# Down projection of a two-layer decoder step: three of four column pairs with the tokens divided 512 and 32 in place of 272 and 272

## The diff under test

For the first three pairs the halves are gone. `down_whole` takes the weights of a block once through, and for each tile of the hidden width and each column tile makes three matmuls on the 512 prompt tokens and three on the 32 sample tokens. `post_whole` squares and copies the whole pair after its last block, where `post_half` did so by halves, and VectorE adds the squares in one instruction. The last pair and all other stages are as before.

```diff
+                def down_whole(n):
+                    pair, k0, nk = DOWN[n]
+                    g, pos, ends = pair % 2, DOWN0 + n, k0 + nk == FT
+                    s = slot_of(pos)
...
+                    pe.wait_ge(w_hi_made[s], split_count(l, pos, 0))
+                    pe.wait_ge(w_lo_made[s], split_count(l, pos, 0))
+                    for i in range(nk):
+                        k = k0 + i
+                        hi, lo = from_f(k)
+                        for ct in range(2):
+                            wh, wl = (w[s][:, i, P * ct:P * ct + P] for w in (w_hi, w_lo))
+                            for out, t in ((ps[:, 4 * g + ct, :], slice(0, SEQ)),
+                                           (ps[:, 4 * g + 2 + ct, 0:NS], slice(SEQ, T))):
+                                pe.matmul(out, wh, hi[:, t], start=(k == 0), stop=False)
+                                pe.matmul(out, wl, hi[:, t], start=False, stop=False)
+                                mm = pe.matmul(out, wh, lo[:, t], start=False, stop=(k == FT - 1))
+                    mm.then_inc(w_used[s], 1)
                 for n in range(N_DOWN - DOWN_TAIL):
-                    for half in range(2):
-                        down_half(n, half)
+                    down_whole(n)
...
+                def post_whole(pair, gain, pos):
+
+                    g = pair % 2
+                    pair_done(act, l, 1, wide_done, 0, pos)
...
+                    rest = ps[:, 4 * g + 2:4 * g + 4, 0:NS]
+                    act.activation(room[:, :, 0:SEQ], ps[:, 4 * g:4 * g + 2, :], ACT.Square)
+                    act.activation(room[:, :, SEQ:T], rest, ACT.Square).then_inc(post_sq.sem, 2)
+                    for ct in range(2):
+                        k = 2 * pair + ct
+                        act.activation(y[:, k, 0:SEQ], ps[:, 4 * g + ct, :], ACT.Copy,
+                                       scale=gain_of(l, gain, k)).then_inc(y_made.sem, 1)
+                        act.activation(y[:, k, SEQ:T], rest[:, ct, :], ACT.Copy,
+                                       scale=gain_of(l, gain, k)).then_inc(y_made.sem, 1)
...
                     if k0 + nk == FT and pair < 3:
-                        for half in range(2):
-                            post_half(1, pair, G_POST_FFN, DOWN0 + n, half)
+                        post_whole(pair, G_POST_FFN, DOWN0 + n)
...
-                    if k0 + nk == FT:
-                        for half in range(2) if pair in (1, 2) else ():
-                            post_add(1, pair, half)
+                    if k0 + nk == FT and pair in (1, 2):
+                        after(post_sq, post_squares(1, pair, 1))
+                        if pair == 2:
+                            after(post_acc, post_order(1, 1, 1))
+                        vec.tensor_tensor(acc[:], acc[:], E[0][:], ALU.add).then_inc(post_acc.sem, 2)
```

More of the change, by code:

```diff
@@ L333, in build @@
         win_done, win_out = signal("win_done", N_WIN // 2), signal("win_out", N_WIN)
-        wide_done = signal("wide_done", 8)
+        wide_done = signal("wide_done", 5)
         gate_done, gate_out = signal("gate_done", SEVEN_FROM), signal("gate_out", 2 * SEVEN_FROM)
@@ L1021, in down_half @@
                         pe.wait_ge(y_made.sem, y_made.at(l, 16 + 2 * (2 * pair + half) + 2))
[L1022 to L1026, removed]
                     ends = k0 + nk == FT
@@ L1029, in down_half @@
                               wide_done if ends else None, after_two=after_two)
+                def down_whole(n):
+                    pair, k0, nk = DOWN[n]
+                    g, pos, ends = pair % 2, DOWN0 + n, k0 + nk == FT
+                    s = slot_of(pos)
+                    if k0 == 0:
+                        pe.wait_ge(y_made.sem, y_made.at(l, 16 + 4 * pair + 4))
+                        if pair < 2:
+                            pe.wait_ge(act_took.sem, act_took_at(l, PAIRS - SEVEN_FROM - 1, g, 4))
+                            pe.wait_ge(vec_took.sem, vec_took_at(l, PAIRS - SEVEN_FROM - 1, g, 3))
+                    if pair == 0:
+                        after(f_lo_made, (k0 + nk) // 2)
+                    pe.wait_ge(w_hi_made[s], split_count(l, pos, 0))
[11 more added lines that the diff above has]
+                    mm.then_inc(w_used[s], 1)
                 for n in range(N_DOWN - DOWN_TAIL):
-                    for half in range(2):
-                        down_half(n, half)
+                    down_whole(n)
                 for half in range(2):
@@ L1109, in post_half @@
                     group = pair % 2
-                    pair_done(act, l, half, wide_done, 4 * norm + pair + 1, pos)
+                    pair_done(act, l, half, wide_done, pair + 1 if norm == 0 else 5, pos)
                     if pair >= 2:
@@ L1118, in post_half @@
                         act.activation(y[:, k, cols(half)], ps[:, 4 * group + 2 * half + ct, 0:H2], ACT.Copy,
+                                       scale=gain_of(l, gain, k)).then_inc(y_made.sem, 1)
[4 more added lines that the diff above has]
+                        after(post_acc, post_order(1, 1, 1))
+                    room = acc if pair == 0 else E[0]
+                    rest = ps[:, 4 * g + 2:4 * g + 4, 0:NS]
[6 more added lines that the diff above has]
+                        act.activation(y[:, k, SEQ:T], rest[:, ct, :], ACT.Copy,
                                        scale=gain_of(l, gain, k)).then_inc(y_made.sem, 1)
```

## The computation

```python
h = rmsnorm(x, g_pre_ffn)
f = jax.nn.silu(h @ w_gate) * (h @ w_up)
x = x + rmsnorm(f @ w_down, g_post_ffn)      # w_down: 2816 x 1024
```

## The kernel as it stood

| | before |
|---|---|
| median of 3 runs | 1300.25 us |
| profiled execution, its own time | 1300.48 us |
| its span | 1298.7 us |
| mean granted TensorE clock | 0.993 |
| PE busy | 1276.2 us, 98%, 10425 matmuls |
| PEld (weight loads) busy | 1247.4 us, 96%, 10425 loads |
| VectorE busy | 870.9 us, 67% |
| ScalarE busy | 557.6 us, 43% |
| chain that ended last: share of TensorE | 91% |

### Profiler output for the unedited kernel

How to read it: one execution, slowest core, us unless ns; L and a number is a source line. 1 busy time by engine, 2 the same in 40 slices (tenths; PEclk the granted TensorE clock), 3 DMA queues, 4 the chain that set the end, 5 groups by cost and what they waited for, 6 DMA issues and landing times.

```text
span 1298.7 us, 26206 instructions
## 1 busy us (share of the span) xinstructions
PE 1276.2 (98%) x10425; PEld 1247.4 (96%) x10425; DVE 870.9 (67%) x1231; ACT 557.6 (43%) x899; POOL 36.2 (3%) x60
## 2 busy tenths in 40 slices
PE   6999999999999999999999999999999999999997
PEld 6999998999999999999999999899999999999996
DVE  6855778498888788522587566857878787872225
ACT  4633223454355556522344512245454555562222
POOL 3000002000000000000020000010000000000000
PEclk9999998999999999999999999999999999999999
DMA  7322223222333333223252221142134333312321
GB/s 233 98 66 81 67 66 103 99 66 72 108 98 97 97 99 96 74 90 107 75 168 66 82 82 51 60 158 80 35 91 121 97 97 97 97 61 86 114 66 69
DMA packets 110410, 119.10 MB, mean 92 GB/s; under 512 B 4512, under 2 KB 107064, under 8 KB 110072
## 3 DMA queue, kind: packets, MB, share of 16 engines
q1 hardware_dynamic: 107392, 108.57, 27.6%
q0 software_dynamic: 2496, 8.24, 1.9%
q10 hardware_dynamic: 440, 1.09, 0.3%
HBM read 113.20 MB, written 4.69 MB: 91 GB/s over the span
## 4 chain that ended last, share of the span: by engine, by line
PE 91%; DVE 6%; DMA 1%; issue 1%; ACT 1%; ACTq 0%; DVEq 0%; SPq 0%
PE ps L625 20%; PE ps L627 20%; PE ps L626 19%; PE ps L1007 8%; PE ps L1009 8%; PE ps L1008 8%; PE ps L655 1%; PE ps L775 1%; PE ps L794 1%; PE ps L815 1%; DVE p_lo L1832 1%; DVE r_pre L1473 1%; PE ps L855 1%; DMA w_raw<-in_w_gate 1%; DVE a_lo L1811 1%
## 5 line engine op out<-in xcount | busy, mean ns | idle before, releaser
L625 PE MATMUL ps<-h_hi,w_hi 128*128 128x272 f32 x1216 | 361.4, 297 | 5.0 <-DVE w_lo L1400 3.4
L627 PE MATMUL ps<-h_lo,w_hi 128*128 128x272 f32 x1216 | 351.9, 289 | 0.0
L626 PE MATMUL ps<-h_hi,w_lo 128*128 128x272 f32 x1216 | 350.3, 288 | 0.0
L1400 DVE TENSOR_TENSOR w_lo<-w_raw,w_hi 128x1024 fp32r<-128x1024 f32 (+1 forms) x140 | 164.4, 1189 | 171.7 <-ACT w_hi L1070 171.1
L1007 PE MATMUL ps<-a_hi,p_hi 128*128 128x272 f32 x896 | 260.0, 290 | 2.7 <-DVE evac L1852 2.4
L1009 PE MATMUL ps<-a_lo,p_hi 128*128 128x272 f32 x896 | 259.3, 289 | 0.0
L1008 PE MATMUL ps<-a_hi,p_lo 128*128 128x272 f32 x896 | 258.0, 288 | 0.0
L625 PEld LDWEIGHTS ps<-h_hi,w_hi 128*128 128x128 f32 x1216 | 230.2, 189 | 13.2 <-issue 6.1
L626 PEld LDWEIGHTS ps<-h_hi,w_lo 128*128 128x128 f32 x1216 | 231.2, 190 | 2.4 <-issue 2.0
L627 PEld LDWEIGHTS ps<-h_lo,w_hi 128*128 128x128 f32 x1216 | 229.6, 189 | 0.0
L1070 ACT ACTIVATE w_hi<-w_raw 128x1024 fp32r<-128x1024 f32 (+1 forms) x140 | 142.0, 1031 | 163.0 <-DMA w_raw<-in_w_down 116.3
(11 more groups left out here) (203 smaller groups left out, 1651.8 us busy)
## 6 DMA issues: line engine op xcount, KB each, us to landing
w_raw<-in_w_in SPq DMA_DIRECT2D x52, 512.0 KB, 3.8
w_raw<-in_w_gate SPq DMA_DIRECT2D x44, 512.0 KB, 3.8
w_raw<-in_w_up SPq DMA_DIRECT2D x44, 512.0 KB, 3.7
w_raw<-in_w_down SPq DMA_DIRECT2D x40, 512.0 KB, 3.4
w_raw<-in_w_out SPq DMA_DIRECT2D x16, 512.0 KB, 3.6
tab<-in_table POOLq DMA_DIRECT2D x2, 1520.0 KB, 6.4
st_s<-in_state_ret POOLq DMA_DIRECT2D x8, 256.0 KB, 4.2
out<-st_s POOLq DMA_DIRECT2D x16, 128.0 KB, 5.7
```

Of the source, the lines that this page charges most:

```text
L625: pe.matmul(out, wh, hi[:, cols(half)], start=begins, stop=False)
L626: pe.matmul(out, wl, hi[:, cols(half)], start=False, stop=False)
L627: mm = pe.matmul(out, wh, lo[:, cols(half)], start=False, stop=ends)
L1400: vec.tensor_tensor(w_lo[s][:, 0:nk, :], w_raw[s][:, 0:nk, :], w_hi[s][:, 0:nk, :], ALU.subtract)\
```

## Expected

The prediction took TensorE to bound the down projection: a 512-column and a 32-column matmul take about 342 ns against 252, 90 ns more, times 792 is 71 us, all on the path. Forecast 1371 us, range 1323 to 1380.

## On the chip

The kernel now needs 5.7% more time.

| | before | after |
|---|---|---|
| median | 1300.09 us (1297.81 to 1301.05, 4 runs) | 1374.52 us (1374.2 to 1375.95, 4 runs) |
| ratio after to before | | 1.0572, 95% interval 1.0559 to 1.0585 |
| profiled execution, its own time | 1300.48 us | 1375.95 us |
| its span | 1298.7 us | 1373.8 us |
| mean granted TensorE clock | 0.993 | 0.991 |

What follows compares the result with a forecast made beforehand.

Steps and rivals of the forecast that it cites:

- TensorE bounds the stage, and what counts is the step from one matmul to the next: Down projection: TensorE is busy for all 128.36 us of the window, 126 ns from one matmul to the next.
- A weight load of 128 columns holds the path for 106 ns: Down projection: of a 128-column load's 188 ns, 106 hold the path and 82 are latency; 32 columns can't hide it.
- A short matmul takes 118 to 126 ns: Three changed pairs: each matmul of 32 columns was estimated at 118 to 126 ns, its columns alone at 13 ns.
- A long matmul takes 216 to 226 ns: Three changed pairs: each 512-column matmul was estimated at 216 to 226 ns, its 240 further columns at 100 ns.
- Later squares and copies of whole pairs cost nothing: ScalarE, changed pairs: about as much work as before, with a whole pair of slack before the banks are needed: nothing.
- The rival of loads at one cycle per column, 25 to 35 us: Changed pairs: a 32-column matmul takes about 65 ns; the change costs 25 to 35 us, 1325 to 1335 us; no own chance.
- The way to a faster kernel, with the loads all hidden at steps of 28 ns: Changed pairs: short matmuls' loads hide; 28 beside 216 ns, 244 against 252; 6 us less, 1294 us; faster 0.06.

## Review

### Why the prediction was right, and by what margins

The main cause of the measured outcome: while a matmul of 32 columns runs, the weights of the next matmul are loaded, 128x128 of them, which takes 110 ns; the 32 columns themselves would take about 15 ns (an estimate, at the 0.46 ns per column measured below), and so can't hide it. With the tokens divided 272 and 272, two matmuls take 252 ns and hide their loads; divided 512 and 32 they take 344 ns. The columns are as many as before, and what is added is the unhidden part of one load (about 110 - 15 = 95 ns by the estimate, 93 measured). 93 ns for each of the 792 twos of a long and a short matmul are 73.4 us, which the two down projections are longer by; the medians differ by 74.4.

- *TensorE bounds the stage, and what counts is the step from one matmul to the next.* Right. Of the 75.1 us that the span grew, 73.4 lie in the two stretches, one in each layer, that hold the three changed pairs. The printed duration of a 32-column matmul (263 ns mean in two of its three places) is no measure of its cost of 110 ns.
- *A weight load of 128 columns holds the path for 106 ns,* worked out from loads of 64 columns at 135 ns and of 128 at 188. Right: loads made while short matmuls run follow each other at 0.11 us. With only 64 weight columns loaded for the short matmuls they do so at 0.05 to 0.06. The page "TensorE: Matmul & The Clock Gate" of the Trainium skill states in its section "LDWEIGHTS (loading the stationary operand)" a time of columns over 1.2, in ns, which is 107 for 128 columns; the trace agrees to within 3%, at 110.
- *A short matmul takes 118 to 126 ns.* Too much: it takes 110, the load alone. The upper figure is the 126 ns of a matmul before, taken as if the load had set it; but a load of that size takes 110 ns, so it was the 272 columns that set it. For the lower figure no working is given; 106 ns and the 12 ns by which 126 exceeds the 113 of the columns would make it, and no such extra showed.
- *A long matmul takes 216 to 226 ns.* Too little: it takes 234 to 235. The prediction counted 240 further columns at 2.4 GHz, 100 ns. Measured are 109 ns: 512 columns in 235 and 272 in 125.8 are both 0.46 ns per column, in place of 0.417, and 448 columns took 0.20 to 0.21 us. So most of the 12 to 13 ns by which 272 columns exceed 113 ns is a share of the columns and grows with them; by these two widths a fixed part can be some 2 or 3 ns (an estimate: 125.8 - 272 x 109 / 240). The same page of the Trainium skill gives, in its section "Back-to-back issue gap", an isolated gap of columns over 2.4 plus 2.5 ns: an estimate of 216 ns for 512 columns and 116 for 272. The trace differs, with 235 and 125.8, and decides.
- The two misses cancel, and that is luck: each of the two terms was off by 8 to 18 ns, which is 6 to 14 us over 792 twos, and in opposite directions. Together they were forecast at 342 ns and measured at 344; 90 ns more was forecast, 93 measured; hence 1371 us against 1374.52, inside the range of 1323 to 1380. The mechanism and the direction don't rest on that luck; that the forecast came within 4 us does.
- *Later squares and copies of whole pairs cost nothing.* Right. With the widths put back to 272 and 272 and the whole-pair order and evictions kept, the kernel took 1300.67 us, 0.9997 of before (0.9987 to 1.0006).
- *The rival of loads at one cycle per column, 25 to 35 us.* It didn't hold for these loads: with 128-column loads the short step is 110 ns, not 65. (By its own terms, 65 ns beside 216 to 226 in place of 252, it would have cost 23 to 31 us.) It rested on 16 loads of 64 columns within 0.54 us, 0.03 us each, that go to the two column halves of the array in turn and use 32 rows. The 64-column loads in the kernel with half loads, all on one half and on 128 rows, took 0.05 to 0.06 us each. Which of these differences makes the others faster isn't shown.
- *The way to a faster kernel, with the loads all hidden at steps of 28 ns.* It didn't happen. With long and short matmuls in turn, where loads that run further ahead would have made good the short ones, the kernel took 1374.11 us, and a long and a short one together still took 0.34 us.

That the load, and not the few columns or a fixed cost, sets the short step is shown by two kernels. With the tokens divided 448 and 96, the matmuls of 96 columns step at the same 0.11 us as those of 32 did, and the kernel took 1349.87 us. With half as many weight columns loaded for the short matmuls, and half of their outputs left out, the kernel took 1344.3 us, 30 us less; it would have been 40 to 43 had each short matmul been held by its own load, but it is the load of the following matmul that holds it, and one short matmul in three is followed by a long one with a full load.

### What to carry to other kernels

When moving columns are divided among matmuls that each load their weights, price each matmul by the longer of its columns and the next load (here 0.46 ns per column, and 110 ns for a 128-column load), and keep every part above the point where they meet. Here that is about 240 columns, an estimate (110 / 0.46): of the widths that ran, 96 columns were held by the load and 272 were not. Above it, by this price, any division costs the same; below it, columns taken from a short matmul save nothing and cost their full time in the long one. One pass over a block's weights in place of two was worth nothing by itself: with the count of matmuls unchanged and 272 columns in each, the kernel took 1300.67 us beside 1301.29 before.

### What the runs showed of the hardware that was not expected

- A float32r stream goes at 0.46 ns per column at a granted clock of 1.00 (125.8 ns for 272, 235 for 512), about a tenth slower than one column per cycle of 2.4 GHz. Three widths show that it goes with the columns; the reason stays open.
- Only one weight load runs ahead: six loads whose sum (6 x 110 = 660 ns) is less than the columns beside them (3 x 235 + 3 x 15 = 750 ns) took 1.03 to 1.04 us in either order.
- A load of weights that are already there is made again: with long and short matmuls in turn, each short one had the same weights as the long one before it, and the trace still has a load for each of the 10425 matmuls. With 0.34 us for a long and a short one, only one of the two loads was left unhidden, which by the order is not the second one. But it takes the one place ahead, so the load of new weights behind it was left to the short matmul, and the kernel took 1374.11 us. What leaving the second load out would give wasn't run.
